# Retention scores as 384 columns with reordered steps, and attention whose values are interleaved with the output projection by query half

## The edit

- In `weighted`, heads 1 to 3 use `wide`: one matmul of 384 columns over S_hi and S_lo side by side, and one of 192. The sum then lies in two halves of a bank, and VectorE reads it with two operations instead of one.
- The sample's row product is made with the state as weights, directly in its transposed form; the copy by ScalarE and the transposes ("t4" on TensorE) go. "t4" follows "t3" directly.
- The last head's steps are reordered: the mean comes ahead of output chunks of the head before, and two such chunks stand between variance and mix instead of one ahead of it. The 14 filler matmuls ahead of the last output go.
- The norms of the raw rows, their tables and several weight splits move to other places in the order of ScalarE and VectorE; the first decay state and the copies of the caches are loaded later; Silu of the gate moves for heads 0 to 2.
- In the attention the softmax division moves from ScalarE to VectorE, the sample is the third unit instead of the fourth, values are accumulated in separate banks for each query half, the weights w_o are permuted so that output chunks 0 to 3 need only half 0, and half 1 is turned and multiplied between those chunks. There are 13 `keep_warm` matmuls instead of 25.

```diff
+    steps += [("scores", h), ("mean", h - 1), ("gate", h, 0), ("gated", h - 1), ("u", h, 0), ("var", h - 1), ("u", h, 1), ("t1", h), ("mix", h - 1), ("o", h)]
+    steps += [("gate", h, 1), ("t2", h), ("gate", h, 2), ("gate", h, 3), ("t3", h), ("t4", h), ("mean", h), ("out", h - 1, 0)]
+    steps += [("gated", h), ("var", h), ("out", h - 1, 1), ("out", h - 1, 2), ("mix", h), ("out", h - 1, 3)]
-    steps += [("t4", h - 1), ("scores", h), ("gate", h, 0), ("mean", h - 1), ("u", h, 0), ("gated", h - 1), ("var", h - 1), ("u", h, 1), ("t1", h), ("mix", h - 1), ("o", h)]
-    steps += [("gate", h, 1), ("t2", h), ("gate", h, 2), ("gate", h, 3), ("t3", h), ("out", h - 1, 0), ("t4", h), ("out", h - 1, 1)]
-    steps += [("mean", h), ("gated", h), ("out", h - 1, 2), ("var", h), ("mix", h), ("out", h - 1, 3)]
...
-N_WARM, WARM_MIX, WARM_QUERIES, WARM_PAIR, WARM_NEXT, WARM_TURN, WARM_OUT = 70, 14, 9, 3, 2, 5, 6
+N_WARM, WARM_TURN, WARM_PAIR, WARM_OUT = 70, 4, 3, 6
...
+                        w = xr_hi[:, t, at], xr_lo[:, t, at]
+                        if h == 0:
+                            last = three(ps[:, bank, 0:width], w, (S_hi[:, t, 0:width], S_lo[:, t, 0:width]), t == 0, t == JT - 1)
+                        else:
+                            last = wide(halves(bank, NQ), w, S_hl[:, :, t, 0:NQ], t == 0, t == JT - 1)
...
+                for e in range(ET):
+                    rows, out = slice(P * e, P * e + P), ps[:, BANK_SMALL, T4_AT + TD * e:T4_AT + TD * e + TD]
+                    for x in range(2):
+                        pe.matmul(out, s0[:, h % 2, x, rows], qd[:, x, 0:TD], start=(x == 0), stop=False)
+                    last = pe.matmul(out, v_stk[0:STK, rows], k_stk[0:STK, DK:DK + TD], start=False, stop=True)
...
-                pe.matmul(ps[0:STK, 1, :], k_stk[0:STK, DK:DK + STK], v_stk[0:STK, :], start=True, stop=False)
-                for x in range(2):
-                    last = pe.matmul(ps[0:STK, 1, :], qd[:, x, :], s0[:, h % 2, x, :], start=False, stop=(x == 1))
...
-                if h == RH - 1 and i == 0:
-                    filler(0, WARM_MIX)
...
+                        rest = u_rest[:, d % 2, :]
+                        ch.link(stt(rest, halves(bank, NQ)[:, 0, :], g_col(G_RET, d), hi, ALU.mult, ALU.subtract))
+                        stt(lo, halves(bank, NQ)[:, 1, :], g_col(G_RET, d), rest, ALU.mult, ALU.add).then_inc(u_lo_done, 1)
...
+                if k == 2:
+                    key_rows()
                     query_columns(0)
+                if k == 4:
+                    pair_scores(0, 0)
+                    pair_scores(0, 1)
+                if k == KT - 1:
+                    query_columns(1)
...
+            cached_scores()
+            pair_scores(1, 0)
+            pair_scores(1, 1)
             pe.wait_ge(v1_done, 2)
+            keep_warm(PT_BANKS[0], WARM_TURN)
             turn(0)
             turn(1)
+            turn(SAMPLE)
+            keep_warm(PV_BANKS[0][0], WARM_PAIR)
...
+                if (k, half) == (0, 1):
+                    turn(SAMPLE + 1)
+                if (k, half) == (1, 1):
+                    late_pair(SAMPLE + 1)
+                if (k, half) == (2, 0):
+                    turn(SAMPLE + 2)
+                if (k, half) == (3, 0):
+                    late_pair(SAMPLE + 2)
```

More of the change, by code:

```diff
@@ L64, in retention_steps @@
         if h == 1:
[L65 to L69, removed]
+            steps += [("t3", 0), ("t4", 0)]
+        steps += [("q", h + 1, 0), ("q", h + 1, 1)]
         if h:
@@ L79, in retention_steps @@
         if h:
-            steps += [("gate", h, 0), ("t2", h), ("gate", h, 1), ("gate", h, 2), ("t3", h), ("gate", h, 3)]
+            steps += [("gate", h, 0), ("t2", h), ("gate", h, 1), ("gate", h, 2), ("t3", h), ("t4", h), ("gate", h, 3)]
         else:
@@ L561, in _ @@
                 elif kind == "t1" and h == 0:
+                    load_state(0)
                     gp.wait_ge(S_lo_done, 1)
                     load_head(1)
+                    for name, out in (("cache_k", "ck_s"), ("cache_v", "cv_s")):
+                        gp.dma_start(A[out][0:WIN - TD, :], A[name][TD:WIN, :]).then_inc(kv_out, 16)
                 elif kind == "t4":
@@ L744, in _ @@
                     split_before(AT["gate", 0, 2] + 1)
+                    gate_second(h, step[2], chunks[0])
                     if step[2] == 2:
                         row_norms()
-                    gate_second(h, step[2], chunks[0])
-                    if step[2] == 2:
                         ahead(chunks[0])
@@ L754, in _ @@
                     if h == 0:
-                        for n in range(JT):
+                        copy(xr_hi[:, 0, :], row_raw[0][:, :]).then_inc(row_hi_done, 1)
+                        split_before(AT["k", 1, 0] + 1)
+                        for n in range(1, JT):
                             copy(xr_hi[:, n, :], row_raw[n][:, :]).then_inc(row_hi_done, 1)
+                    else:
+                        gate_silu(h - 1)
                     width = S_WIDTH(h)
@@ L760, in _ @@
                 elif kind == "u":
+                    if step[2]:
+                        ahead(AT["o", h])
                     weighted(h, step[2])
@@ L916, in turned, with attended @@
                 copy(pT[:, at, 1, :], src[:, 0:n, 1, :]).then_inc(pt_done, 1)
[L918 to L928, removed]
+            def attended(jp, u):
+                act.wait_ge(pv_mm, 2 * jp + u + 1)
+                at = slice(4 * jp + 2 * u, 4 * jp + 2 * u + 2)
+                last = copy(o_hi[:, at, 0:OWN], ps[:, PV_BANKS[jp][u], 0:P].rearrange("p (j q) -> p j q", j=2))
+                if jp == 0:
+                    src = ps[:, PV_BANKS[0][u], PVS_AT:PVS_AT + 16].rearrange("p (a j t) -> p a j t", a=2, j=2)
+                    last = copy(by_half(o_hi)[:, :, u, :, OWN:N1], src)
+                last.then_inc(oatt_done, 1)
+            split_before(N_O1 + 4)
+            exponentials(0)
+            exponentials(1)
+            query_columns(1)
             act.wait_ge(used, N_V1 + 2)
@@ L1099, in weighted @@
                     for t in range(JT):
-                        last = three(ps[:, bank, 0:width], (xr_hi[:, t, at], xr_lo[:, t, at]), (S_hi[:, t, 0:width], S_lo[:, t, 0:width]), t == 0, t == JT - 1)
+                        w = xr_hi[:, t, at], xr_lo[:, t, at]
+                        if h == 0:
+                            last = three(ps[:, bank, 0:width], w, (S_hi[:, t, 0:width], S_lo[:, t, 0:width]), t == 0, t == JT - 1)
+                        else:
+                            last = wide(halves(bank, NQ), w, S_hl[:, :, t, 0:NQ], t == 0, t == JT - 1)
                     last.then_inc(u_mm, 1)
@@ L1147, in sample_rows @@
                 last.then_inc(upd_mm, 1)
[L1149 to L1154, removed]
             def column_mean(h, at, done, tiles):
@@ L1194, in _ @@
             do = {"q": queries, "k": keys, "gate": gate, "scores": scores, "t1": sample_scores, "u": weighted, "o": values,
-                  "t2": sample_values, "t3": sample_rows, "t4": sample_outputs, "mean": mean, "var": variance, "out": out, "norm": input_norm}
+                  "t2": sample_values, "t3": sample_rows, "mean": mean, "var": variance, "out": out, "norm": input_norm}
             pe.wait_ge(ones_set, 1)
@@ L1199, in _ @@
             for step in STEPS:
-                if step[0] not in ("gated", "mix"):
+                if step[0] not in ("t4", "gated", "mix"):
                     do[step[0]](*step[1:])
@@ L1340, in outputs @@
                 pe.wait_ge(pt_done, i + 1)
-                u, col, bank = NKV * jp + g, P * jp, PV_BANKS[g // 2]
-                pe.matmul(ps[rows, bank, col:col + P], v_own[0:N1, dims], pT[0:N1, u, 0, :], start=True, stop=False)
-                pe.matmul(ps[rows, bank, col:col + P], v_halo[:, dims], pT[:, u, 1, :], start=False, stop=True)
+                u, bank = NKV * jp + g, PV_BANKS[jp][g // 2]
+                pe.matmul(ps[rows, bank, 0:P], v_own[0:N1, dims], pT[0:N1, u, 0, :], start=True, stop=False)
+                return pe.matmul(ps[rows, bank, 0:P], v_halo[:, dims], pT[:, u, 1, :], start=False, stop=True)
             def sample_outputs_of(pair):
@@ L1348, in sample_outputs_of @@
                     rows, dims = slice(HD * (g % 2), HD * (g % 2) + HD), slice(HD * g, HD * g + HD)
-                    out, q = ps[rows, PV_BANKS[pair], PVS_AT:PVS_AT + 16], slice(32 * g, 32 * g + GROUP * TD)
+                    out, q = ps[rows, PV_BANKS[0][pair], PVS_AT:PVS_AT + 16], slice(32 * g, 32 * g + GROUP * TD)
                     pe.matmul(out, v_own[0:N1, dims], pT[0:N1, UNITS - 1, 0, q], start=True, stop=False)
@@ L1402, in turned_rows, with late_pair @@
                         last.then_inc(h1_mm, 1)
+            def late_pair(i):
+                pe.wait_ge(s1_max, SAMPLE + 3)
+                outputs(i, 1, 2 * (i - SAMPLE - 1))
+                outputs(i, 1, 2 * (i - SAMPLE - 1) + 1).then_inc(pv_mm, 1)
```

(61 more changed lines are left out.)

140 lines of the change are left out of this document (61 added, 79 removed).

## What the kernel has to compute

```python
def _retention_layer(x, pos, s0, ln, w_in, w_out, chunk):     # 4 heads, DK 256, DV 512
    proj = _rms(x, ln) @ w_in                                 # q, k, v, gate
    q, k = _rope(q, pos), _rope(k, pos) * (RET_DK ** -0.5)
    o, s_fin = _retention(q, k, v, s0, chunk)                 # scores * decay mask, times v; state update
    mu, var = mean(o), mean(square(o - mu))                   # per token and head
    o = (o - mu) * rsqrt(var + EPS)
    return (silu(gate) * o) @ w_out, s_fin
...
def _window_layer(x, pos, kk, vv, mask, ln, w_q, q_norm, sink, w_o, banded):   # 16 heads, 4 key heads, HD 64
    q = _rope(_rms(_rms(x, ln) @ w_q, q_norm), pos)
    s = where(mask, q @ k^T * HEAD_DIM ** -0.5, -1e30)
    m = maximum(max(s), sink); p = exp(s - m); denom = sum(p) + exp(sink - m)
    return ((p / denom) @ v) @ w_o
# layer 0: x + retention, x + SwiGLU;  shared k, v;  layer 1: x + window attention, x + SwiGLU
```

## Where the time went without the edit

| | us |
|---|---|
| time before, median of 3 | 612.33 |
| profiled execution, its own time | 615.35 |
| its span, slowest core (0) | 613.8 |
| spans of the 8 cores | 608.3 to 613.8 |
| PE busy | 589.0 (96%) |
| DVE busy | 449.3 (73%) |
| ACT busy | 355.7 (58%) |

### Its profile

One profiled execution on the slowest core, in us unless ns is written; L12 is line 12 of the kernel. 1 busy time (PEld: TensorE's weight loads), 2 busy tenths in 40 slices (PEclk: granted clock), 3 DMA queues, 4 the chain that ended last, 5 costly groups with the idle time before them and its releaser, 6 DMA issues.

```text
span 613.8 us, 11885 instructions; the slowest of 8 cores (608.3 to 613.8 us)
## 1 busy us (share of the span) xinstructions
PE 589.0 (96%) x3911; PEld 524.4 (85%) x3911; DVE 449.3 (73%) x668; ACT 355.7 (58%) x568; POOL 126.2 (21%) x139
## 2 busy tenths in 40 slices
PE   8989999999999998999899999999999988999996
PEld 8979998999999988999799999999996665666663
DVE  4679466677758775777789877757668756999982
ACT  5554235434553446557577666656465677988870
POOL 0143031302240222023425554530020100000000
PEclk9998999999999999999899999999999998999999
DMA  7894153553555262363899977756627986899970
GB/s 218 233 319 154 35 158 119 178 167 111 166 196 172 62 209 74 106 206 126 260 332 343 324 226 220 238 176 209 214 93 234 341 275 224 248 324 341 319 276 19
DMA packets 35411, 126.52 MB, mean 206 GB/s; under 512 B 4233, under 2 KB 4510, under 8 KB 35352
## 3 DMA queue, kind: packets, MB, share of 16 engines
q1 hardware_dynamic: 33120, 118.56, 60.0%
q0 software_dynamic: 1936, 6.90, 3.5%
q10 hardware_dynamic: 296, 0.30, 0.2%
HBM read 122.97 MB, written 3.03 MB: 205 GB/s over the span
## 4 chain that ended last, share of the span: by engine, by line
PE 79%; DVE 6%; DMA 5%; issue 4%; ACT 3%; POOL 1%; SPq 0%; DVEq 0%; ACTq 0%; POOLq 0%
PE ps L1008 22%; PE ps L1009 11%; PE ps L1001 10%; PE ps L1003 10%; PE ps L1002 10%; DMA w_raw<-in_wr 3%; PE ps L1010 3%; PE ps L1047 3%; PE ps L1046 3%; DMA row_raw<-in_xrow 2%; DVE w_lo L1476 1%; PE ps L1365 1%; ACT w_hi L643 1%; PE ps L1071 1%; PE ps L1254 1%
## 5 line engine op out<-in xcount | busy, mean ns | idle before, releaser
L1476 DVE TENSOR_TENSOR w_lo<-w_raw,w_hi 128x1024 fp32r<-128x1024 f32 x77 | 97.6, 1270 | 28.0 <-ACT w_hi L643 27.8
L643 ACT ACTIVATE w_hi<-w_raw 128x1024 fp32r<-128x1024 f32 x78 | 82.0, 1053 | 34.9 <-DMA w_raw<-in_wr 10.8
L1476 DVE TENSOR_TENSOR lo<-raw,hi 128x1024 fp32r<-128x1024 f32 x48 | 57.8, 1219 | 6.3 <-ACT hi L643 6.1
L1008 PE MATMUL ps<-x2g,hi 128*128 128x392 f32 x182 | 54.5, 361 | 1.8 <-DVE lo L1476 1.5
L643 ACT ACTIVATE hi<-raw 128x1024 fp32r<-128x1024 f32 x48 | 49.8, 1054 | 2.1 <-PE ps L1003 1.4
L1009 PE MATMUL ps<-x2g,lo 128*128 128x196 f32 x208 | 48.8, 255 | 0.0
L1476 DVE TENSOR_TENSOR w_lo<-raw,w_hi 128x1024 fp32r<-128x1024 f32 x32 | 38.6, 1219 | 4.5 <-ACT w_hi L643 4.1
L1008 PE MATMUL ps<-x2g,w_hi 128*128 128x392 f32 x126 | 39.5, 373 | 1.4 <-DVE x2g L1480 0.8
L1009 PEld LDWEIGHTS ps<-x2g,lo 128*128 128x128 f32 x208 | 39.3, 190 | 0.0
L1001 PE MATMUL ps<-S_hi,xr_hi 128*128 128x192 f32 (+1 forms) x128 | 36.6, 286 | 1.8 <-DVE u_hl L1480 1.3
L643 ACT ACTIVATE u_hl<-ps,gain 128x192 fp32r<-128x192 f32 (+1 forms) x32 | 14.1, 447 | 39.8 <-PE ps L1003 39.8
(11 more groups left out here) (382 smaller groups left out, 1839.4 us busy)
## 6 DMA issues: line engine op xcount, KB each, us to landing
raw<-in_w SPq DMA_DIRECT2D x84, 512.0 KB, 8.2
w_raw<-in_wr SPq DMA_DIRECT2D x64, 512.0 KB, 4.3
w_raw<-in_w SPq DMA_DIRECT2D x37, 512.0 KB, 7.0
more_raw<-in_w SPq DMA_DIRECT2D x31, 512.0 KB, 11.3
row_raw<-in_xrow SPq DMA_DIRECT2D x4, 512.0 KB, 10.7
s<-in_state POOLq DMA_DIRECT2D x4, 512.0 KB, 5.9
out_st_s<-s POOLq DMA_DIRECT2D x4, 512.0 KB, 5.3
dec<-in_dec POOLq DMA_DIRECT2D x4, 384.0 KB, 4.5
```

Of the source, the lines that this page charges most:

```text
L643: copy = lambda out, src, **kw: S.activation(out, src, ACT.Copy, **kw)
L1008: pe.matmul(out, w[0], x, start=first, stop=False)
L1476: tt = lambda out, a, b, op: V.tensor_tensor(out, a, b, op)
```

## On the chip

Change in run time: +1.3%.

The changed kernel takes 620.00 us (median of 4 runs, 619.61 to 620.94) against 612.14 us of the kernel before (median of 4 runs, 611.2 to 612.66): a ratio of 1.0131, 95% interval 1.0115 to 1.0147. The forecast was 604.2 us.

What follows compares the result with a forecast made beforehand. TensorE was taken to bound the kernel in the retention layer; savings of about 4.2, 2, 3.5 and 0.5 us made about 10 us, less 2 us for what comes back, giving 604.2 us, range 600 to 609.5.

Steps and rivals of the forecast that it cites:

- TensorE bounds the kernel, so what it no longer has to do comes off the end.: Retention layer: TensorE is busy 96% of the span, its matmuls without idle time, so work removed shortens the kernel.
- The wide u product: First term, retention layer: 96 triples of matmuls become pairs, 0.045 us each, about 4.2 us saved, taken in full.
- The last head: Second term, ahead of the last head's output: useful work replaces 1.85 us of fillers and covers most of a 0.35 us stop, about 2 us.
- The attention, 3.5 us.: Third term: twelve warming matmuls go (2.2 us) and second-half query work slides between output chunks, about 3.5 us in all.
- The sample's rows and the norms: Sample's rows and the earlier norm work, counted as 0.5 us saved together.
- I take off 2 us for what comes back: Deduction of 2 us: VectorE and ScalarE nearly full from 500 us on; clock may dip elsewhere with fewer warming matmuls.
- The strongest way to the other side: VectorE falls behind in the u steps, delaying weights, and the attention's clock drops behind stops; both together about 616 us.
- the delayed low halves: Low halves of weights, delayed 1 us a chunk over the twelve value chunks if VectorE falls behind in the u steps.

## Review

### Why the prediction was wrong

The kernel was forecast 8 us faster and became 7.9 us slower (620.00 against 612.14 us, ratio 1.0131). The main cause is TensorE's granted clock in the retention layer. On the median core the half-clock time went from 7 to 28 us, which costs 11 us more. Its largest single source is the sample's row product in its new form: 20 matmuls of 4 columns a head, with the state as weights. Alone in the kernel before, that form cost 5.3 us (1.0087); with 68 columns in each matmul, at the same number and pace, it cost nothing (0.9992). In the changed kernel the same alteration gave back 4.2 us. The rest of the clock's cost stands behind TensorE's stops in the last head. Against it stand 3.4 us that the changes behind the retention layer save, most of them in the attention.

- **"TensorE bounds the kernel, so what it no longer has to do comes off the end."** The first half held: TensorE is 95% busy after as well. The second failed. Busy time does not say at which clock: 78 matmuls fewer, and 590.6 us busy instead of 589.0.
- **The wide u product, one matmul of 384 columns and one of 192 in place of three of 192, 96 times: 4.2 us, taken in full.** The size of the saving in TensorE was about right: 0.28 us a pair against 0.33 a triple is 4.8 us (the forecast's 0.045 us a pair gives 4.3, and the 0.29 and 0.33 us that it read give 3.8). That it reaches the end was wrong: alone, the part made the kernel 0.27% slower (interval 0.05 to 0.49%). TensorE's stop in head 3, for banks which ScalarE is late to read behind a table load of 1.28 us, grew from 1.3 to 2.4 us, and the clock halved behind it, on 7 of 8 cores. The prediction set VectorE's two operations against TensorE's 1.16 us for one feature tile, as an average; what counts is the one place where the drain is late and the ring of three banks is full.
- **The last head: 1.85 us of fillers and a stop of 0.35 us replaced by useful work, about 2 us.** The fillers and that stop went. But the new order made stops of 3.3 us (for the bank of the first gate chunk, with the mean now ahead of it) and of 1.2 to 1.8 us for VectorE's additions into x_loc, and half clock behind them. Putting the old tail and the fillers back, in the changed kernel with 68 columns in the row product, the narrow u product and the mean at its old place, took the ratio from 1.0036 to 1.0003, about 2 us the other way, within intervals that overlap.
- **The attention, 3.5 us.** This held: with the retention layer as before and the rest changed, the kernel took 0.9945 of the time, 3.4 us less, and the stretch from the shared keys to the second SwiGLU was 1.0 to 4.8 us shorter, 3.1 on the median core.
- **The sample's rows and the norms, 0.5 us saved together.** This is the step that decided. By work the product comes out nearly even: from its first matmul to the next projection it takes 2.8 us a head, where the old form took 2.4 and its transposes 0.4. The clock behind it was put at nothing, and alone it made the kernel 5.3 us slower. The norms' new places show no gain either; they belong to 3.6 us of the loss that no run divides.
- **"I take off 2 us for what comes back", with the clock.** The mechanism was named, the place and size were wrong. It was looked for in the attention, where the warming matmuls were fewer; there the clock did no worse (between 450 and 560 us 4 of 8 cores show a half-clock stretch, 6 before). In the retention layer, where it had stood at full speed on every core between 90 and 290 us, nothing was taken off.
- **The strongest way to the other side** was put at 616 us, by VectorE's delay of weights and the attention's clock. The direction was this, the cause for the most part another. Of the delayed low halves one came: the stop for w_lo ahead of the last head's value product grew from 1.0 to 1.8 us, and the clock halved behind it on 5 of 8 cores.

The clock fell in two ways here. One is behind a stop: from 240 to 242.5 us TensorE of core 4 was busy for 0.44 us, then the clock halved. The other is behind no stop at all: TensorE was busy through 157.5 to 165 us and the clock halved at 161.6 us, in the last of the matmuls that move 4 columns each.

The Trainium skill, page "TensorE: Matmul & The Clock Gate", section "What's actually happening", says that the gate passes either half or all of the clock's pulses, by how busy TensorE has recently been. By that rule a pair of matmuls of 392 and 196 columns would take about twice as long in a stretch, and the trace agrees: 0.54 us instead of 0.29 us.

The Trainium skill, same page "TensorE: Matmul & The Clock Gate", section "HAM oscillation — how this bites in real kernels", puts the falls down to pauses of TensorE. The fall behind the stop of 3.3 us agrees with that in kind; the fall at 161.6 us, with TensorE busy throughout, does not, and the measurement decides.

What stays open: how the last 3.6 us of the retention layer's loss divide among norms, loads and splits; whether the other bank, in which the sums of 68 columns went, had a part in what they gave back; and why some cores show a stretch that others with the same program do not.

### What to carry to other kernels

When TensorE is the bound, price a change of its instructions twice: by the distance between their starts, and by what they do to the granted clock of the work behind them, since a run of matmuls with very few columns kept PE busy here and still cost 1.7 us or more a time. Padding such matmuls with unused columns, from 4 to 68, was free (0.56 us for a group of five either way); it took the whole loss away where the product stood alone, and 4.2 us of it in the changed kernel. A saving on the bound engine reaches the end only where its buffers drain in time, so look at the longest stop in the stage, and at every table load near it, before taking an average in full; fillers that look like waste may be holding the clock.

### What the runs showed of the hardware

- Five matmuls (128x128 weights in four, 68x128 in one) take 0.56 us from group to group with 4 columns and with 68 columns: in this range the columns cost no time.
- The clock halves behind such a run with 4 columns: in the changed kernel on 6 of 8 cores at 220 to 230 us and on all at 268 to 282 us, with no stop of TensorE over 0.25 us in the 12 us before. With the product alone in the kernel before it did so at 98 to 108 us on 7 of 8 cores, behind a stop of 0.4 us, and with 68 columns, behind one of 0.5 us, on none.
- The half-clock stretches between 90 and 300 us in the changed kernel last 3.4 or 6.8 us each; at half the speed, one of 3.4 us costs 1.7 us by estimate. A stop of 1.3 us in the last head had none behind it on any core; at 2.4 us in the same place, 7 of 8 cores had one.
- Cores with the same program differ by 13 us in span in the changed kernel (606.6 to 619.4 us) and by 5.5 us before (608.3 to 613.8), and half-clock time goes with that in part: 38 us on the slowest core and 21 us on the fastest, but 21 us also on one that takes 614.6 us. The metric takes the slowest core, so such stretches can cost more than their mean.
